# Two-layer hybrid encoder trunk on 8 cores: decay rows, states' second product, PSUM banks and filler matmuls of the output stage

## The chip, the cores and the metric

The kernel runs on the 8 cores of one Trainium2 chip, one sequence of the batch on each core. All cores run the same program, with no exchange between them. The metric is the device time in microseconds of the slowest core.

## The reference

Two layers, each `x <- x + W_out . concat[SSD, differential attention, neighbourhood attention](W_in . RMSNorm(x))`, x of 2048 x 1024 a core. The part that the change touches is the last third of a layer, the output of the SSD branch and the output projection:

```python
scores = einsum('bclhn,bcshn->bhcls', cm, bm) * exp(segsum(a))          # within a chunk of 128
y_diag = einsum('bhcls,bcshp->bclhp', scores, x)
y_off  = einsum('bclhn,bchpn->bclhp', cm, entering) * exp(a_cs)          # from the states of other chunks
y = y_f + y_b + (dsk[0] + dsk[1])[:, None] * xs                          # forward and backward scan
y = y * silu(z); y = rmsnorm_by_group(y) * norm_w                        # 2 groups of 512
...
x = x + concat([y_ssd, y_diff, y_na]) @ w_out                            # 2048 -> 1024
```

## The kernel before

A layer is six stages with a barrier of all five engines (`barrier`) between them: projections and attention, projections and neighbourhood attention, the convolution with the scan of the states (`cv_*`), and last the **output stage** (`mo_*`). In layer 0 the output stage also makes the next layer's normalised, transposed input (`fuse`: tiles `O.hb`, transposed by PE in L1854, copied to `c.hdnT` by ScalarE in L2037). Each engine runs a list of its own, written out by hand; counting semaphores tie the lists together. PE is TensorE, DVE VectorE, ACT ScalarE, POOL GpSimd, and SP issues most DMAs.

The output stage goes through 32 **units** (`NU`): a chunk of 128 tokens times one of the two head groups (512 columns). For unit u the engines do this:

- `mo_A` (L1792): four matmuls with 32 rows of contraction into banks 0 to 3 make the exponents of the decays from `S.wT` and the decay rows `c.Rr`, which SP fetches from `csp_d` (L1749, four small DMAs a chunk). DVE picks the upper or lower triangle (L1915, two halves), ACT takes the exponential (L2006), DVE multiplies by the scores `S.G` into `S.Mt` (L1930, "M"). `mo_A(u + 2)` waits half by half for M of unit u + 1, as the banks are the same.
- PE makes the **states' first product** (L1829, bank 6), which DVE scales into `S.ya` (L1910); then eight small matmuls of M with the inputs `S.Xb` (L1837 and L1842, "Y", bank 5); then the **states' second product** (L1846), bank 6 again, so it waits for `m_ya`; DVE scales it into `S.yb` (L1922). POOL adds `ya` and `yb` (L1984); in the next unit DVE adds Y (L1907), POOL multiplies by the gate (L1979), ACT squares and scales (L2045, L2033), PE transposes (L1869), ACT copies (L2020).
- PE does one **half of the output projection** of a token tile, five units late (`LAG = 5`): 16 matmuls of 512 columns into bank 4 (`mo_out`, L1811), eight behind the first product and eight behind Y. The first of them waits until DVE has added the half before to x out of the same bank (L1898, `o_add`). There are 32 such halves, in u = 5 to 36; units 32 to 36 have nothing else on PE but the last transposes.

PE's list for a unit, in order: first product, 8 projection matmuls, t3 and Y, second product, the transposes of the next layer's input (every other unit, layer 0), 8 projection matmuls, `mo_A(u + 2)`, the transposes of unit u - 2. DVE's list for a unit: L1898 (half of the unit before), L1907, L1910, L1915 twice, L1922, L1930 twice, and in every other unit of layer 0 L1937 (`O.hb`).

At the stage's head SP issues, after the barrier, the norm weights (layer 0), then for chunk 0 the decay rows, the inputs `xs` (L1753), the states (L1757), and the same for chunk 1. ACT's first instructions (L2000) and POOL's (L1947) wait for `xs`; ACT's exponentials come behind L2000 on its list. At its end each engine goes to the barrier in front of the next layer's projections (L521), whose weights' last two quarters POOL loads once the last projection halves are done.

Of the kernel before, what the change touches and what calls it, by code (L numbers as in the profile page):

```python
# [17 lines left out]
NL = 2  # L18
# [507 lines left out]
def q_done(u, tt, j):  # L526
    if u == 2 and tt < 2:
        return 3 * u * NT + 2 * (j - 1) + tt + 1
    return 3 * (u * NT + tt) + j


def prep_pe(c, e, P, u):
# [969 lines left out]
def cv_pe(c, e, l):  # L1502
    S = c.S
    for tb in range(4):
        cv_proj(c, e, l, 0, tb, -1)
    for T in range(NSLOT):
        n, s = T // 8, T % 8
        if n + 1 < NCH and s < 4:
            cv_proj(c, e, l, n + 1, s, T)
        elif n < NCH and s >= 4:  # L1510
            cv_conv(c, e, l, n, s - 4, T)
        else:
            cv_state_pe(c, e, l, T)
        if G_at(T) is not None:
            cv_G(c, e, l, G_at(T))
        if T == 15:
            U = l * NUN + 2
            for i in range(4):
                e.wait_ge(c.c_ev, 4 * (U - 1) + i + 1)
                for j in range(8):  # L1520
                    tt = (i % 2) * 8 + j
                    t = e.transpose(c.bank(OUT[i]).bitcast(BF16)[:, j * 128:(j + 1) * 128],
                                    S.BT[i // 2][:, tt * 128:(tt + 1) * 128], c.ident)
                t.then_inc(c.c_out, 1)


def cv_pre(c, e, l, n, tb):
# [157 lines left out]
def cv_sp(c, e, l):  # L1685
    S = c.S
    for i in range(2):
        e.wait_ge(c.n_st[i], 16 * (l + 1) * 8)
    for i in range(4):
        e.wait_ge(c.z_st[i], 16 * 8 * (l + 1))  # L1690
    e.dma_start(out=S.snT, in_=c.ssd_norm_w[l:l + 1, :].rearrange("o (k p) -> p (o k)", p=128),
                allow_slow_non_contiguous=True).then_inc(c.w_sn, 16)
    e.dma_start(out=S.cbx, in_=c.conv_b[l:l + 1, 0:1024].partition_broadcast(128)).then_inc(c.w_sn, 16)
    for T in range(NSLOT):
        n, s = T // 8, T % 8
        j = ws_at(T)
        if j is not None:
            if j >= 2:
                e.wait_ge(c.w_os, 16 * l + j - 1)
            e.dma_start(out=S.ws[j % 2], in_=c.w_out[l, j // 2 * 128:(j // 2 + 1) * 128, (j % 2) * 512:(j % 2) * 512 + 512]  # L1700
                        ).then_inc(c.w_s[j % 2], 16)
        if step_at(T) and (step_at(T)[1] % 4 == 3 or step_at(T)[1] == NST - 1):
            cv_store(c, e, l, *step_at(T))
        if n < NCH and s >= 4 and CONV[n][0] == "x":
            x, i = CONV[n][2], s - 4
            e.wait_ge(c.c_ev, 4 * (l * NUN + conv_unit(n)) + i + 1)
            e.dma_start(out=c.xs_d[i * 4:(i + 1) * 4, :, x * 128:(x + 1) * 128].rearrange("t p c -> p t c"),
                        in_=S.xst[x % 3][:, i * 4:(i + 1) * 4, :]).then_inc(c.c_xst[x % 3], 16)
    for x in (5, 6, 7):
        e.wait_ge(c.c_xst[x % 3], xst_loads(l, x))  # L1710
    for d in range(2):
        for i in range(2):
            e.wait_ge(c.b_st[d][i], 16 * 8 * (l + 1))
# [9 lines left out]
NU = 2 * NT  # L1723
LAG = 5
# [11 lines left out]
    return (m // 2, m % 2) if 0 <= m < NU else None  # L1736


def mo_sp(c, e, l, xsrc, xdst):
    S, O = c.S, c.O  # L1740
    if l + 1 < NL:
        e.dma_start(out=O.nwb, in_=c.norm_w[l + 1:l + 2, :].partition_broadcast(128)).then_inc(c.o_nw, 16)
    for ci in range(NT + 5):
        if ci < NT:
            U = l * NU + 2 * ci
            if ci >= 2:
                e.wait_ge(c.m_A, 2 * (U - 2))
            for q in range(4):
                e.dma_start(out=c.Rr[ci % 2][32 * q + 24:32 * q + 27, :], in_=c.csp_d[ci, q]).then_inc(c.m_R[ci % 2], 16)  # L1749
            if ci >= 3:  # L1750
                e.wait_ge(c.m_Xb, U - 4)
                e.wait_ge(c.m_t3, U - 4)
            e.dma_start(out=S.xs[ci % 3], in_=c.xs_d[ci]).then_inc(c.m_xs[ci % 3], 16)  # L1753
            if ci >= 3:
                e.wait_ge(c.m_yo2, U - 4)
            for d in range(2):
                e.dma_start(out=S.Sc[ci % 3][:, d, :], in_=c.s_d[d][ci]).then_inc(c.m_Sc[ci % 3], 16)  # L1757
        if 1 <= ci < NT + 1:
            cz = ci - 1
            if cz >= 2:  # L1760
                e.wait_ge(c.m_yz, l * NU + 2 * (cz - 1))
            e.dma_start(out=S.sz[cz % 2], in_=c.sz_d[cz]).then_inc(c.m_sz[cz % 2], 16)
# [30 lines left out]
        t.then_inc(c.m_A, 1)  # L1793


def mo_out(c, e, l, tt, n, ks):
    S, O = c.S, c.O
    T = l * NT + tt
    if ks[0] == 0:
        if T + n >= 1:  # L1800
            e.wait_ge(c.o_add, 2 * T + n)
        if n == 0:
            e.wait_ge(c.m_ys, l * NU + 2 * tt + 2)
            e.wait_ge(c.o_y[tt // 2 % 2], 16 * (4 * l + tt // 4 + 1))
        if tt == 0 and n == 0:
            e.wait_ge(c.w_os, 16 * (l + 1))
            for j in (2, 3):
                e.wait_ge(c.w_o[j], 16 * (l + 1))
    for k in ks:
        lhs = S.yst[(2 * tt + k // 4) % 6][:, k % 4, :] if k < 8 else O.yt[tt // 2 % 2][:, k - 8, (tt % 2) * 128:(tt % 2) * 128 + 128]  # L1810
        t = e.matmul(c.bank(4), lhs, c.Wo[:, k, n * 512:(n + 1) * 512], start=(k == 0), stop=(k == 15))  # L1811
    if ks[-1] == 15:
        t.then_inc(c.o_mm, 1)


def mo_pe(c, e, l):
# [4 lines left out]
    for u in range(NU + 10):  # L1821
# [7 lines left out]
            e.matmul(c.bank(6), S.CT[g][:, tok], S.Sc[ci % 3][:, 0, g * 512:(g + 1) * 512]).then_inc(c.m_yo1, 1)  # L1829
        if out_half(u):  # L1830
            mo_out(c, e, l, *out_half(u), range(8))
        if u < NU:
            Y = c.bank(5)
            e.wait_ge(c.m_t3, U + 1)
            if u >= 1:
# [6 lines left out]
                t = e.matmul(Y[:, h * 64:(h + 1) * 64], S.Mt[u % 2][:, h, :], S.Xb[u % 3][:, h * 64:(h + 1) * 64],  # L1842
                             start=False, stop=True, skip_group_check=True)
            t.then_inc(c.m_Y, 1)
            e.wait_ge(c.m_ya, U + 1)
            e.matmul(c.bank(6), S.CT[g][:, tok], S.Sc[ci % 3][:, 1, g * 512:(g + 1) * 512]).then_inc(c.m_yo2, 1)  # L1846
        tt = hdn_tile(u - 1)
        if fuse and tt is not None:
            e.wait_ge(c.o_hb, tt + 1)
# [5 lines left out]
            t.then_inc(c.o_tr, 1)  # L1855
        if out_half(u):
            mo_out(c, e, l, *out_half(u), range(8, 16))
        if u + 2 < NU:
            mo_A(c, e, l, u + 2)
        if 2 <= u < NU + 2:  # L1860
# [18 lines left out]
def mo_dve(c, e, l):  # L1879
    S, O = c.S, c.O  # L1880
    fuse = l + 1 < NL
    if fuse:
        e.wait_ge(c.o_nw, 16)
    for u in range(-1, NU + 9):
        ci, g = u // 2, u % 2
        U = l * NU + u
# [1 line left out]
        if out_half(u - 1):  # L1888
            tt, n = out_half(u - 1)
            T = l * NT + tt  # L1890
            if n == 0:
                e.wait_ge(c.o_x[tt % 2], 16 * (8 * l + tt // 2 + 1))
                if tt >= 2:
                    e.wait_ge(c.o_st[tt % 2], 16 * (8 * l + tt // 2))
                    if fuse:
                        e.wait_ge(c.o_sq, tt - 1)
            e.wait_ge(c.o_mm, 2 * T + n + 1)
            e.tensor_tensor(out=O.ot[tt % 2][:, n * 512:(n + 1) * 512], in0=c.bank(4), in1=O.xt[tt % 2][:, n * 512:(n + 1) * 512],  # L1898
                            op=ALU.add).then_inc(c.o_add, 1)
        p = u - 1  # L1900
        if 0 <= p < NU:
# [30 lines left out]
        tt = hdn_tile(u)  # L1932
        if fuse and tt is not None:
            e.wait_ge(c.o_rs, tt + 1)
            if tt >= 2:
                e.wait_ge(c.o_tr, tt - 1)
            e.scalar_tensor_tensor(out=O.hb[tt % 2], in0=O.ot[tt % 2], scalar=O.ss[:, tt:tt + 1], in1=O.nwb,  # L1937
                                   op0=ALU.mult, op1=ALU.mult).then_inc(c.o_hb, 1)
# [339 lines left out]
```

## Time and profile before

| | |
|---|---|
| three runs | 2306.46, 2404.91 (median), 2519.14 us |
| profiled execution | 2304.7 us; span of the slowest core (core 2) 2303.1 us; the cores span 2289.2 to 2303.1 us |
| busy, share of the span | PE 87%, ACT 65%, DVE 59%, PE weight loads 48%, POOL 40% |
| output stage of layer 0 (core 2) | from about 943 to about 1189 us |
| output stage of layer 1 (core 2) | from about 2087 us to the end |

A busy share is an average over stages with different limits, so what follows is read from the two output stages alone. All times are of core 2, in us from the start of its span. A matmul's record is longer than the distance to the next one, as matmuls overlap; distances between starts are what counts.

### The profile page before, as it was taken

Reading aid. Unit: us, or ns where it says so; the run is one execution under the profiler, and the core shown is the slowest. Engines: PE = TensorE matmul, PEld = TensorE weight load, DVE = VectorE, ACT = ScalarE, POOL = GpSimd, SP = SyncE. Lnnn points to the kernel's source line nnn. Section 1 sums busy time; section 2 is a strip of 40 time slices with the busy share of each in tenths; the row PEclk is TensorE's granted clock in tenths of the full one; section 3 lists DMA queues with packets and bytes.
Section 4 is the critical chain, followed back from the end, with each engine's and each line's share of the span. In section 5 each row is a group of like instructions: output and inputs, shape, how many; then the busy total and the mean of one; then the engine's idle time right before and its main releaser. Section 6 shows DMA issues by size and latency. Waiting matters only on the chain.

```text
span 2303.1 us, 50640 instructions; the slowest of 8 cores (2289.2 to 2303.1 us)
## 1 busy us (share of the span) xinstructions
PE 1998.5 (87%) x16127; PEld 1110.8 (48%) x16308; DVE 1365.2 (59%) x2090; ACT 1500.2 (65%) x2266; POOL 918.2 (40%) x911
## 2 busy tenths in 40 slices
PE   2997999799788998588879989997998889985998
PEld 0454666455455465234334456664545555642443
DVE  2674454446688166688835635444566871666885
ACT  1567999656677466567633489995556865665663
POOL 2783110145311255377717711002452112544774
PEclk8998999899799999699999989998997999995999
DMA  9115000100643675596650050001007426655774
GB/s 180 49 38 76 11 9 11 36 4 6 133 142 117 129 165 146 160 264 217 194 114 1 1 79 9 11 11 36 1 8 167 140 103 122 163 151 174 248 261 147
DMA packets 198469, 232.06 MB, mean 101 GB/s; under 512 B 42812, under 2 KB 152380, under 8 KB 196168
## 3 DMA queue, kind: packets, MB, share of 16 engines
q1 hardware_dynamic: 147688, 196.17, 27.0%
q0 software_dynamic: 50528, 32.64, 11.0%
q8 instruction: 143, 2.34, 0.4%
q14 instruction: 110, 0.90, 0.1%
HBM read 185.65 MB, written 75.76 MB: 114 GB/s over the span
## 4 chain that ended last, share of the span: by engine, by line
PE 66%; DVE 11%; issue 9%; ACT 7%; DMA 3%; POOL 2%; another core or an unknown queue 1%; DVEq 0%; SPq 0%; ACTq 0%; POOLq 0%
PE psall L521 18%; PE psall L783 12%; PE psall L770 7%; PE psall L1433 6%; PE psall L1811 5%; PE psall L953 3%; PE psall L1459 3%; PE psall L932 2%; DVE arena L1930 2%; DMA arena<-w_in 2%; ACT arena L1043 2%; DVE arena L1071 2%; PE psall L1478 2%; PE psall L1452 1%; DVE psall L1915 1%
## 5 line engine op out<-in xcount | busy, mean ns | idle before, releaser
L521 PE MATMUL psall<-arena 128*128 128x512 bf16 x1994 | 463.2, 388 | 51.5 <-DMA arena<-w_in 31.7
L816 ACT ACTIVATE arena<-psall 128x1024 bf16<-128x1024 f32 x512 | 476.4, 1053 | 16.8 <-PE psall L770 16.4
L783 PE MATMUL psall<-arena 128*128 128x129 bf16 x4096 | 334.9, 223 | 9.7 <-DVE arena L843 5.0
L521 PEld LDWEIGHTS psall<-arena 128*128 128x128 bf16 x2048 | 200.0, 99 | 290.8 <-issue 72.0
L783 PEld LDWEIGHTS psall<-arena 128*128 128x128 bf16 x4096 | 237.3, 98 | 136.8 <-issue 132.2
L1811 PE MATMUL psall<-arena 128*128 128x512 bf16 x1008 | 243.9, 386 | 30.3 <-DVE arena L1898 23.9
L1071 DVE TENSOR_TENSOR arena<-arena 128x640 bf16<-128x640 f32 (+1 forms) x256 | 195.2, 795 | 44.9 <-ACT arena L1043 40.7
L770 PE MATMUL psall<-arena 64*128 64x512 bf16 x1024 | 202.7, 389 | 6.3 <-ACT arena L816 3.1
L1397 POOL TENSOR_TENSOR arena<-arena 128x512 bf16<-128x512 f32 x128 | 132.1, 1061 | 169.4 <-ACT arena L1550 130.7
L824 POOL TENSOR_SCALAR arena<-arena 128x4 f32<-128x4 f32 x32 | 15.7, 489 | 451.7 <-DVE arena L861 451.7
L692 POOL TENSOR_TENSOR arena<-arena 128x16 f32<-128x16 f32 x64 | 191.8, 2996 | 9.5
L1043 ACT ACTIVATE arena<-psall 128x640 f32<-128x640 f32 (+1 forms) x256 | 167.3, 683 | 24.8 <-PE psall L932 13.6
L1433 PE MATMUL psall<-arena 128*128 128x512 bf16 x744 | 174.1, 382 | 6.5 <-SPq L390 5.1
L570 ACT ACTIVATE arena<-psall 128x1024 f32<-128x1024 f32 x64 | 65.4, 1023 | 160.5 <-PE psall L521 160.4
L1811 PEld LDWEIGHTS psall<-arena 128*128 128x128 bf16 x1024 | 97.3, 99 | 141.2 <-issue 44.2
L1094 POOL TENSOR_TENSOR arena<-arena 128x256 bf16<-128x256 f32 x64 | 56.6, 885 | 257.1 <-DVE arena L1084 257.1
L953 PE MATMUL psall<-arena 128*128 128x512 bf16 x458 | 148.2, 398 | 10.2 <-issue 7.0
L664 DVE TENSOR_REDUCE arena<-arena 128x16 f32<-128x1024 f32 x64 | 77.9, 1219 | 115.9 <-ACT arena L570 115.2
L843 DVE COPY arena<-psall 128x387 f32<-128x387 f32 (+1 forms) x96 | 43.6, 509 | 171.6 <-PE psall L783 171.6
L932 PE MATMUL psall<-arena 64*128 64x128 bf16 x1216 | 118.1, 229 | 26.1 <-ACT arena L1043 23.3
L1627 DVE TENSOR_TENSOR psall<-psall,arena 128x256 f32<-128x256 f32 x224 | 86.2, 427 | 90.3 <-ACT arena L1568 88.7
L639 DVE TENSOR_TENSOR arena<-psall,arena 128x1024 f32<-128x1024 f32 x64 | 78.1, 1220 | 80.7 <-POOL arena L692 80.7
(192 smaller groups left out, 3516.9 us busy)
## 6 DMA issues: line engine op xcount, KB each, us to landing
arena<-x SPq DMA_DIRECT2D x48, 512.0 KB, 5.5
arena<-na_tab SPq DMA_DIRECT2D x16, 1344.0 KB, 6.6
arena<-w_in POOLq DMA_DIRECT2D x20, 1024.0 KB, 19.6
sz_d<-arena SPq DMA_DIRECT2D x64, 256.0 KB, 2.5
xs_d<-arena SPq DMA_DIRECT2D x64, 256.0 KB, 3.4
arena<-xs_d SPq DMA_DIRECT2D x32, 512.0 KB, 4.6
arena<-s_d SPq DMA_DIRECT2D x64, 256.0 KB, 5.1
arena<-sz_d SPq DMA_DIRECT2D x32, 512.0 KB, 5.9
```

What stands on the lines that cost most here:

```text
L521: t = e.matmul(out, c.hdnT[:, k, tt * 128:(tt + 1) * 128], w, start=(k == 0), stop=(k == 7))
L692: e.tensor_tensor(out=ss, in0=ss, in1=bc(c.mhalf, [128, 16]), op=ALU.pow).then_inc(c.q_rs, 1)
L770: t = e.matmul(bank, D.qkT[pr, 4 + h, kt * 128:(kt + 1) * 128], D.qkT[pr, h, qb * 512:(qb + 1) * 512])
L783: t = e.matmul(c.bank(4 + bk)[:, off:off + 129], D.Pt[i % 3][:, a * 128:(a + 1) * 128], D.V[:, kt, h, :], start=(kt == 0 and off == 0), st ...
L816: e.activation(out=D.Pt[i % 3], in_=c.psall[:, (i % 2) * 1024:(i % 2 + 1) * 1024], func=AF.Exp).then_inc(c.a_P, 1)
L932: t = e.matmul(c.psall[:, o:o + 128], N.qkT[pr, 4 + hh // 2, kb * 128:(kb + 1) * 128], N.qkT[pr, hh // 2, i * 128:(i + 1) * 128])
L953: t = e.matmul(z_bank(c, m), c.hdnT[:, k, tt * 128:(tt + 1) * 128], c.Wz[g][:, k, :], start=(k == 0), stop=(k == 7))
L1043: e.activation(out=N.Tb[n % 3][:, 0:nb * 128], in_=c.psall[:, (n % 2) * 1024:(n % 2) * 1024 + nb * 128], func=AF.Exp).then_inc(c.n_T, 1)
L1071: e.tensor_tensor(out=N.Pb[n % 3][:, 0:nb * 128], in0=N.Tb[n % 3][:, 0:nb * 128], in1=N.tab[hh % 2][:, base * 128:(base + nb) * 128], op=A ...
L1397: e.tensor_tensor(out=S.Xd[d][j][:, :, (x % 2) * 128:(x % 2) * 128 + 128].rearrange("p t (h c) -> p t h c", c=64), in0=S.xst[x % 3][:, 4 * ...
L1433: t = e.matmul(c.bank(tb % 2), cv_w(c, n)[:, k, :], c.hdnT[:, k, tb * 512:(tb + 1) * 512], start=(k == 0), stop=(k == 7))
L1811: t = e.matmul(c.bank(4), lhs, c.Wo[:, k, n * 512:(n + 1) * 512], start=(k == 0), stop=(k == 15))
```

## The change

Four edits, all around the output stage, in both layers:

1. SP issues the decay rows of chunks 0 and 1 at the end of the convolution stage, in front of the barrier (`mo_rows` in `cv_sp`); in the output stage only chunks 2 and up. The norm weights are issued behind chunk 2's states, and DVE waits for them at the first `O.hb` and no longer at the head of its list.
2. The states' second product stands in front of t3 and Y on PE's list, with its wait for `m_ya`.
3. The last four halves of the projection (m = 28 to 31, u = 33 to 36) alternate between bank 0 and bank 4, and each waits for one addition less.
4. Filler matmuls (identity times identity, 512 columns, bank 4, the result is not used): 14 at the end of PE's list for the convolution stage, and five in each of the two places where the projection's eights would be, in units 0 to 4.

```diff
+def fill(c, e, bank, n):
+    for _ in range(n):
+        e.matmul(bank.rearrange("p (a b) -> p a b", b=128), c.ident, bc(c.ident.unsqueeze(1), [128, 4, 128]))
 def cv_pe(c, e, l):
...
+    fill(c, e, c.bank(4), 14)
 def cv_sp(c, e, l):
...
+    e.wait_ge(c.s_rind, 32 * (l + 1))
+    for ci in range(2):
+        mo_rows(c, e, ci)
     for x in (5, 6, 7):
         e.wait_ge(c.c_xst[x % 3], xst_loads(l, x))
...
+def mo_rows(c, e, ci):
+    for q in range(4):
+        e.dma_start(out=c.Rr[ci % 2][32 * q + 24:32 * q + 27, :], in_=c.csp_d[ci, q]).then_inc(c.m_R[ci % 2], 16)
 def mo_sp(c, e, l, xsrc, xdst):
     S, O = c.S, c.O
-    if l + 1 < NL:
-        e.dma_start(out=O.nwb, in_=c.norm_w[l + 1:l + 2, :].partition_broadcast(128)).then_inc(c.o_nw, 16)
...
             if ci >= 2:
                 e.wait_ge(c.m_A, 2 * (U - 2))
-            for q in range(4):
-                e.dma_start(out=c.Rr[ci % 2][32 * q + 24:32 * q + 27, :], in_=c.csp_d[ci, q]).then_inc(c.m_R[ci % 2], 16)
+                mo_rows(c, e, ci)
...
+            if ci == 2 and l + 1 < NL:
+                e.dma_start(out=O.nwb, in_=c.norm_w[l + 1:l + 2, :].partition_broadcast(128)).then_inc(c.o_nw, 16)
...
+def out_bank(c, m):
+    return c.bank(0 if m > NU - LAG and (m - NU + LAG) % 2 else 4)
 def mo_out(c, e, l, tt, n, ks):
+    m = 2 * tt + n
     if ks[0] == 0:
         if T + n >= 1:
-            e.wait_ge(c.o_add, 2 * T + n)
+            e.wait_ge(c.o_add, 2 * T + n - (1 if m > NU - LAG else 0))
...
-        t = e.matmul(c.bank(4), lhs, c.Wo[:, k, n * 512:(n + 1) * 512], start=(k == 0), stop=(k == 15))
+        t = e.matmul(out_bank(c, m), lhs, c.Wo[:, k, n * 512:(n + 1) * 512], start=(k == 0), stop=(k == 15))
 def mo_pe(c, e, l):
...
         if out_half(u):
             mo_out(c, e, l, *out_half(u), range(8))
+        elif u < LAG:
+            fill(c, e, c.bank(4), 5)
         if u < NU:
+            e.wait_ge(c.m_ya, U + 1)
+            e.matmul(c.bank(6), S.CT[g][:, tok], S.Sc[ci % 3][:, 1, g * 512:(g + 1) * 512]).then_inc(c.m_yo2, 1)
             Y = c.bank(5)
...
             t.then_inc(c.m_Y, 1)
-            e.wait_ge(c.m_ya, U + 1)
-            e.matmul(c.bank(6), S.CT[g][:, tok], S.Sc[ci % 3][:, 1, g * 512:(g + 1) * 512]).then_inc(c.m_yo2, 1)
...
         if out_half(u):
             mo_out(c, e, l, *out_half(u), range(8, 16))
+        elif u < LAG:
+            fill(c, e, c.bank(4), 5)
 def mo_dve(c, e, l):
-    if fuse:
-        e.wait_ge(c.o_nw, 16)
...
-            e.tensor_tensor(out=O.ot[tt % 2][:, n * 512:(n + 1) * 512], in0=c.bank(4), in1=O.xt[tt % 2][:, n * 512:(n + 1) * 512],
+            e.tensor_tensor(out=O.ot[tt % 2][:, n * 512:(n + 1) * 512], in0=out_bank(c, 2 * tt + n), in1=O.xt[tt % 2][:, n * 512:(n + 1) * 512],
...
+            if tt == 0:
+                e.wait_ge(c.o_nw, 16)
```

## Rows read from the trace of the kernel before

**Rows 1.** Windows: busy us (instructions) by engine, PE's granted clock, DMA share, GB/s

```profile
core 2: us, PE busy (x) PEld busy (x) DVE busy (x) ACT busy (x) POOL busy (x), PEclk, DMA share, GB/s
1000.00:1150.00 150.00, 130.94 (x883) 61.66 (x898) 130.30 (x198) 103.73 (x196) 119.24 (x142) 0.98 0.72 223
...
2132.00:2260.00 128.00, 123.09 (x788) 55.87 (x802) 113.70 (x184) 80.56 (x161) 96.21 (x115) 1.00 0.79 257
```

**Rows 2.** Timeline, layer 0, from convolution to output stage: start, length, instruction [idle before, releaser]

```profile
932.05 7.86 SPq L1681 DMA_DIRECT2D s_d<-arena  x4
...
938.77 0.38 PE L1498 MATMUL psall<-arena 128*128 128x128 bf16 x4
...
942.54 0.43 DVE L1672 TENSOR_TENSOR arena<-arena 128x256 f32<-128x256 f32 x1
943.08 0.34 SPq L1742 DMA_DIRECT2D arena<-norm_w  x1
...
944.76 0.35 SPq L1753 DMA_DIRECT2D arena<-xs_d  x1
...
950.49 1.15 ACT L2000 ACTIVATE arena<-arena 128x512 bf16<-128x512 f32 x2 [10.64 <-DMA arena<-xs_d]
```

**Rows 3.** Timeline, layer 1, the same place

```profile
2083.14 0.59 PE L1498 MATMUL psall<-arena 128*128 128x128 bf16 x4
...
2086.84 0.42 DVE L1672 TENSOR_TENSOR arena<-arena 128x256 f32<-128x256 f32 x1
...
2088.63 0.35 SPq L1753 DMA_DIRECT2D arena<-xs_d  x1
...
2093.15 1.15 ACT L2000 ACTIVATE arena<-arena 128x512 bf16<-128x512 f32 x2 [8.74 <-DMA arena<-xs_d]
```

**Rows 4.** Timeline of PE, layer 0, units 0 to 5

```profile
959.55 1.21 PE L1792 MATMUL psall<-arena 32*128 32x512 bf16 x4 [2.48 <-DVE arena L1930]
...
964.63 1.21 PE L1792 MATMUL psall<-arena 32*128 32x512 bf16 x4 [1.80 <-DVE arena L1930]
...
982.69 3.62 PE L1811 MATMUL psall<-arena 128*128 128x512 bf16 x8
...
987.18 1.89 PE L1811 MATMUL psall<-arena 128*128 128x512 bf16 x8
```

**Rows 5.** Timeline, layer 0, two steady units, the second one with L1937

```profile
1045.90 0.68 DVE L1898 TENSOR_TENSOR arena<-psall,arena 128x512 f32<-128x512 f32 x1
...
1046.98 1.89 PE L1811 MATMUL psall<-arena 128*128 128x512 bf16 x8 [1.21 <-DVE arena L1898]
...
1051.81 0.69 DVE L1898 TENSOR_TENSOR arena<-psall,arena 128x512 f32<-128x512 f32 x1 [0.22 <-PE psall L1811]
...
1052.65 1.89 PE L1811 MATMUL psall<-arena 128*128 128x512 bf16 x8
...
1055.38 0.69 DVE L1922 TENSOR_TENSOR arena<-psall,arena 128x512 f32<-128x512 f32 x1 [0.48 <-PE psall L1846]
...
1058.49 0.68 DVE L1898 TENSOR_TENSOR arena<-psall,arena 128x512 f32<-128x512 f32 x1
```

**Rows 6.** Timeline, layer 1, one steady unit

```profile
2198.84 1.89 PE L1811 MATMUL psall<-arena 128*128 128x512 bf16 x8
...
2200.57 0.38 PE L1837 MATMUL psall<-arena 128*128 128x512 bf16 x1
...
2201.02 0.38 PE L1846 MATMUL psall<-arena 128*128 128x512 bf16 x1
...
2204.45 1.89 PE L1811 MATMUL psall<-arena 128*128 128x512 bf16 x8
```

**Rows 7.** Chain of waits that ended last, layer 0: start, length, what

```profile
1036.95 0.45 PE psall L1854 x8
...
1072.10 3.42 PE psall L1811 x8
```

**Rows 8.** Timelines of PE: behind layer 0's stage; the last half of layer 1

```profile
1189.56 10.69 PE L521 MATMUL psall<-arena 128*128 128x512 bf16 x35 [2.74 <-SPq L390]
...
2295.53 3.61 PE L1811 MATMUL psall<-arena 128*128 128x512 bf16 x16 [0.94 <-DVE arena L1898]
```

## The prediction

> **What bounds the kernel now.** I read the windows of the two output stages first, then the timeline around the place of each edit, and the chain of waits last. The windows show two different stages. In layer 0, PE and DVE are both busy for 131 and 130 of 150 us; in layer 1 PE is busy for 123 of 128 us and DVE for 114 [rows 1]. So layer 0 has a loop through both engines and layer 1 is close to PE's own list. The granted clock in these windows is 0.98 and 1.00, that is nearly all at 2.4 GHz.
>
> The profiled execution took 2304.7 us, which is 4.2% under the median of the three runs shown and beside the lowest (2306.46). My sum is made against 2304.7, and the forecast is for an execution like it.
>
> **Part 1, the head of the stage.** In layer 0 the barrier opens when DVE ends at 942.97; SP's first issue is at 943.08, `xs` is issued at 944.76 and ACT's first instruction starts at 950.49, released by `xs` [rows 2]. ACT's exponentials stand behind it, so everything waits for `xs` and not for the decay rows: making the rows early gains nothing by itself, moving `xs` forward does. With norm weights and rows gone from the queue, `xs` is issued at 943.1, 1.68 us sooner. The load took 5.7 us here, behind the norm weights, and 4.5 us in layer 1, where there are none [rows 2, 3]. The gain is thus 1.7 to 2.9 us; I take 2.3, the middle. In layer 1 `xs` would be issued at about 2087.4 and not 2088.63: 1.25 us [rows 3].
>
> Cost on SP's queue in front of the barrier: the last store of states is issued by 939.9 [rows 2], and eight small issues take about 8 x 0.3 = 2.5 us (the distance 943.08 to 944.76 holds one other issue and four of them). SP gets there at 942.4 and DVE opens the barrier at 943.0: hidden by 0.6 us; without that cover it would cost itself. Moving the norm weights behind chunk 2's states puts one issue of 0.34 us into the SP queue there, with the gate's load behind it, which nobody waits for yet; the first `O.hb` is several units later.
>
> Cost of the 14 fillers in front of the barrier: PE has nothing from 939.15 on [rows 2]. At 2.4 GHz a 512-column matmul takes 1.73/8 = 0.216 us (the distance of the two blocks of [rows 6]), so 3.0 us: hidden, 942.2 against 943.0. At 1.2 GHz it takes 3.41/8 = 0.426 us [rows 4] and 14 take 6.0 us. In layer 1 the clock is down there: four small matmuls take 0.59 us and not 0.38 [rows 2, 3]. The fillers would end between 2086.7 and 2089.7, the barrier opens at 2087.3 now. I take a clock that rises halfway: 0.8 us later. Part 1 is 2.3 + 1.25 - 0.8 = **2.8 us**, bounds 0 and 4.2.
>
> **Part 2, units 0 to 4 and the clock.** After the head's pause PE runs at 1.2 GHz, and a unit takes 5.08 us (start of one `mo_A` to the next), of which PE sits idle for 1.80 waiting for M [rows 4]: 3.28 us of work, a loop through PE, DVE and ACT. The clock is still down when the projection starts in unit 5: its first eight take 3.4 us, and 4.5 us after their start it is up and eight take 1.8 [rows 4]. Ten fillers cost 4.3 us at the low level, so a unit becomes 3.28 + 4.3 = 7.6 us as long as the clock is down: 2.5 us lost a unit. At the high level they cost 2.2 us, PE's own work halves to about 1.7, and 3.9 us fit under the loop, which itself gets shorter by what `mo_A` and the first product save, 0.4 to 0.6 us a unit. Since the clock rose within 4.5 us once PE had full work, I take a filled unit 0 as cold and the units behind it as mostly warm. Per layer: unit 0 loses 1.8 (part of the fillers lie in the wait for M), units 1 to 4 gain 0.45 each, 1.8, and unit 5's first eight gain 3.4 - 1.7 = 1.7 us (less in layer 1, where I take 1.3). Sum of both layers **3.0 us**. Bounds: +6 (unit 0 free) and -8 (in each layer unit 1 cold too, and no gain in unit 5).
>
> **Part 3, the second product.** In the steady units DVE waits at L1922 for the second product, 0.48 us in the unit shown [rows 5]. The product comes 2201.02 - 2200.57 = 0.45 us sooner in front of t3 and Y [rows 6]. DVE would be ready at 1055.38 - 0.48 = 1054.90, so of the 0.45 nearly all counts. The new wait for `m_ya` has behind it Y and the whole rest of PE's list. L1910 ends about 1.9 us after L1898 starts (three DVE operations at 0.6 to 0.7), and the eight matmuls in front end 0.84 + 1.73 = 2.57 us after it (1051.81 to 1052.65, plus eight) [rows 5, 6]: clear by some 0.3 to 0.6 us.
>
> Layer 0 goes in pairs of units of 12.59 us: 5.91 for the one with the transposes, 6.68 for the one with L1937 [rows 5]. In the first DVE waited for PE (0.22 us in front of the second L1898), so PE's list is the limit and nothing is gained. In the second, L1898 follows L1937 with no wait: DVE's chain is the limit and the gain is 0.44 us. From u = 8 to 31 there are 12 such pairs: 5.3 us, and about 1.0 for units 5 to 7, together 6.3.
>
> Layer 1 takes 5.61 us a unit [rows 6]. PE's list with no stall is 1052.65 - 1046.98 = 5.67 less the 0.45 us of the transposes, which layer 1 doesn't have: 5.22 [rows 5, 7]. Up to 0.39 us a unit, if DVE keeps ahead; its own operations add up to about 4.9. I take 0.37 x 26 = 9.6 us. Part 3 is **15.9 us**, bounds 8 (half) and 17.
>
> **Part 4, the tail.** In u = 33 to 36 PE waits for the addition between halves, 0.94 us in the row shown, 0.72 to 1.16 in the others, plus some 0.15 us of overlap lost each [rows 8]. With two banks each half only waits for the addition before the last, long done, so four gaps of about 1.08 us go: 4.3 a layer. In layer 1 the end of the kernel follows: last addition and store. In layer 0 the barrier behind the stage is opened by SP, which waits for the last store, and that follows the last addition [rows 8]. Part 4 is **8.7 us**; late next would be in layer 0 the weights' third quarter, whose load only moves up by three of the gaps: bound 6.5, upper bound 9.
>
> Sum: 2.8 + 3.0 + 15.9 + 8.7 = 30.4, and 2304.7 - 30.4 = **2274 us**, 1.3% faster.
>
> **The rivals.**
> *A. Another wait takes the second product's place*: parts 1, 2 and 4 as above, part 3 gives 2 us and not 15.9. For it: POOL is busy for 119 of 150 us in layer 0, and the DMA share is 0.79 in layer 1 [rows 1]. Against: neither is full, and the gains need 4 to 7%. 2288 us.
> *B. The fillers keep a cold PE busy*: all five units of both layers at 7.6 us and the barriers late by 2.1 and 2.4 us. Cost against before 2 x 5 x 2.4 + 4.5 - 3.5 = 25, gain 24.6: 2305 us. Against it is the rise after a busy stretch in [rows 4].
> *C. Head and first units give nothing*, since ACT waits for `xs` whatever is ahead and fillers give back what they gain: 2304.7 - 24.6 = 2280 us. This is the case where these edits don't do what they say.
> *D. Slower: the clock swings in the steady units.* It fell once in a steady pair of layer 0: eight matmuls at 1072.10 took 3.42 us and not 1.73 [rows 7], after repeated pauses of 1.21 us [rows 5]. Each such fall costs 1.7 us. The change leaves these pauses in place and adds one more wait to PE's list (for `m_ya`). If this brought a fall in each of the 27 pairs of both layers, it would cost 46 us: 2304.7 - 28 + 46 = 2323 us. It decides from about 17 falls on.
> The Trainium skill, "TensorE: Matmul & The Clock Gate", section "A second HAM failure mode: psum-queue depth-cycling", describes this: short idle times between groups of matmuls that work through PSUM banks can let the clock swing between its two levels. By that rule 2323 us would be the result. The trace agrees only for layer 0 and seldom (mean clock 0.98).
>
> **How the numbers follow.** Chances: forecast 0.62, A 0.15, C 0.10, B 0.08, D 0.05. Bounds of the parts taken together give 0 + (-8) + 8 + 6.5 = 6.5 us of gain and 4.2 + 6 + 17 + 9 = 36 us; the second would be joined by 3 to 4 us if the falls of layer 0 went. The low end is 2304.7 - 42 = 2262. The high end is 2302, which takes in A, C and most of B's way. Faster by over 2% (about what a measurement of this kernel can tell from no change) means under 2259 us: 0.06. Slower by over 2% needs far more than D: 0.02. Within 2%: 0.92.
>
> **What would show it.** `xs` issued within 0.2 us of the barrier's opening, and L2000 2 to 3 us sooner; PE at 2.4 GHz in unit 5's first eight in both layers; units 1 to 4 at 4.6 to 4.9 us; L1922's waits for L1846 at 0.1 us or less; 12.15 us a pair in layer 0 and 5.2 to 5.3 us a unit in layer 1; no idle time ahead of the last four halves. I am wrong if PE shows a new idle time in front of L1846, if DVE waits for POOL (L1984) in front of L1907, if units 1 to 4 take 7 us, or if the first matmul behind layer 0's stage doesn't move by 4 us relative to the last unit.

## The result, and the profile after

The changed kernel takes 2274.89 us (median of 4 runs, 2273.76 to 2304.98), and the kernel before 2357.14 us over its four runs (2306.46, 2309.38, 2404.91, 2519.14). Some executions of either kernel are disturbed, with a lower granted clock on some cores, and take longer; every ratio and every single time below is of undisturbed ones alone. Their ratio is **0.986, interval [0.984, 0.988]: 1.4% faster**. The profiled execution of the changed kernel took 2275.4 us, that of the kernel before 2304.7: 29.3 us less, where the sum of the prediction was 30.4.

The windows of the two steady stretches, of core 1 (the slowest, span 2273.8 us), answer to [rows 1]:

```profile
core 1: us, PE busy (x) PEld busy (x) DVE busy (x) ACT busy (x) POOL busy (x), PEclk, DMA share, GB/s
1000.00:1140.00 140.00, 122.60 (x863) 57.51 (x863) 128.34 (x191) 99.00 (x188) 113.95 (x135) 1.00 0.77 230
2132.00:2230.00 98.00, 97.23 (x642) 43.98 (x640) 91.28 (x148) 64.65 (x130) 77.21 (x92) 1.00 0.82 271
```

Layer 1 is now PE's list and little else: 97.2 of 98 us busy, where it was 123 of 128. In layer 0 DVE went from 87% to 92% of the window (part of it is time in which one of its instructions stands beside POOL, see e12), and the granted clock from 0.98 to 1.00.

A kernel of eight cores with spans up to 14 us apart can't be read from one core, so I summed six stretches of each output stage on every core and took the mean of the eight. **Head**: from DVE's last instruction in front of the barrier to ACT's first L2022 (L2000 before). **Units 0 to 4**: from there to the first matmul of the projection. **First halves**: to the third addition (L1918, before L1898). **Steady**: to the 27th. **Tail**: to the 32nd, the last. **Behind**: from the last addition of layer 0 to the first matmul of layer 1 (L521). Means in us:

| kernel | layer 0: head, units 0-4, first halves, steady, tail, behind | layer 1: head, units 0-4, first halves, steady, tail |
|---|---|---|
| before | 7.30, 32.20, 17.64, 155.84, 24.13, 8.75 | 5.67, 32.20, 17.02, 134.24, 23.22 |
| changed | 4.83, 30.46, 15.04, 150.40, 19.71, 9.69 | 4.91, 30.67, 15.04, 127.99, 18.82 |
| changed, run again | 4.75, 30.60, 15.04, 150.41, 19.71, 9.15 | 4.89, 30.84, 15.05, 127.98, 18.82 |

Two executions of the same kernel agree within 0.2 us everywhere but "behind" (0.5), so a stretch shows differences that the total can't. Kernels whose lists are the same in a stretch scatter more: over the experiments below the head takes 4.73 to 4.97 us in layer 0 and 4.50 to 5.16 in layer 1, and layer 0's steady part 149.87 to 150.85. The stages give 16.7 us in layer 0, 14.9 in layer 1, and 0.9 (0.4 in the run again) is lost behind layer 0: 30.7 us.

The head and the first units of layer 0, timeline of core 1 (start, length, instruction), for [rows 2] and [rows 4]:

```profile
937.98 0.38 PE L1503 MATMUL psall<-arena 128*128 128x128 bf16 x4
938.20 3.18 PE L534 MATMUL psall<-arena 128*128 128x512 bf16 x14
939.20 3.02 SPq L1750 DMA_DIRECT2D arena<-csp_d  x8
941.74 0.42 DVE L1678 TENSOR_TENSOR arena<-arena 128x256 f32<-128x256 f32 x1
942.77 0.35 SPq L1764 DMA_DIRECT2D arena<-xs_d  x1
948.04 1.15 ACT L2022 ACTIVATE arena<-arena 128x512 bf16<-128x512 f32 x2 [8.99 <-DMA arena<-xs_d]
...
952.02 1.20 PE L1805 MATMUL psall<-arena 32*128 32x512 bf16 x4 [8.42 <-DVE arena L1950]
953.56 2.23 PE L534 MATMUL psall<-arena 128*128 128x512 bf16 x5
956.30 1.24 PE L534 MATMUL psall<-arena 128*128 128x512 bf16 x5
957.55 0.39 PE L1805 MATMUL psall<-arena 32*128 32x512 bf16 x2
...
962.20 0.39 PE L1805 MATMUL psall<-arena 32*128 32x512 bf16 x2 [0.45 <-DVE arena L1950]
...
978.23 1.89 PE L1829 MATMUL psall<-arena 128*128 128x512 bf16 x8
```

The eight decay rows end on SP at 942.22, after DVE at 942.16, and `xs` is issued 0.61 us behind DVE's end, where SP's first issue came 0.11 us behind it in [rows 2]: SP has become the last at this barrier, by little. The first five fillers of unit 0 take 2.23 us and the next five 1.24: the clock rises to 2.4 GHz inside unit 0, which takes 957.55 - 952.02 = 5.5 us; the next takes 4.65. The eights of unit 5 at 978.23 are at 2.4 GHz, where they took 3.62 us in [rows 4].

### The profile page after: what moved, and what is told of

Its sections match the earlier page's. It is cut to its first block, busy times and chain, and to the rows that moved or that the text cites. A ratio compares the mean times of both kernels' runs of the same rounds, so it can differ in the third digit from the quotient of the medians.

```text
span 2273.8 us, 51079 instructions; the slowest of 8 cores (2260.3 to 2273.8 us)
## 1 busy us (share of the span) xinstructions
PE 2019.6 (89%) x16436; PEld 1113.2 (49%) x16436; DVE 1367.9 (60%) x2090; ACT 1500.7 (66%) x2266; POOL 917.4 (40%) x911
## 4 chain that ended last, share of the span: by engine, by line
PE 74%; issue 7%; ACT 6%; DVE 6%; DMA 4%; POOL 2%; SPq 1%; ACTq 0%; POOLq 0%; DVEq 0%; another core or an unknown queue 0%
PE psall L521 18%; PE psall L788 12%; PE psall L1829 9%; PE psall L775 7%; PE psall L1438 6%; PE psall L958 4%; PE psall L937 3%; PE psall L1464 3%; DMA arena<-w_in 2%; ACT arena L1048 2%; PE psall L1483 2%; PE psall L1457 2%; ACT arena L821 1%; PE psall L1805 1%; PE psall L566 1%
## 5 line engine op out<-in xcount | busy, mean ns | idle before, releaser
L521 PE MATMUL psall<-arena 128*128 128x512 bf16 x2048 | 466.9, 387 | 48.7 <-DMA arena<-w_in 26.9
L821 ACT ACTIVATE arena<-psall 128x1024 bf16<-128x1024 f32 x512 | 476.4, 1050 | 16.6 <-PE psall L775 16.1
L521 PEld LDWEIGHTS psall<-arena 128*128 128x128 bf16 x2048 | 199.8, 99 | 290.1 <-issue 71.0
L1829 PE MATMUL psall<-arena 128*128 128x512 bf16 x1024 | 239.8, 379 | 21.5 <-DVE arena L1918 19.3
L1438 PE MATMUL psall<-arena 128*128 128x512 bf16 x768 | 180.2, 384 | 5.0 <-SPq L390 5.0
L958 PE MATMUL psall<-arena 128*128 128x512 bf16 x512 | 160.9, 399 | 0.9 <-ACT arena L1060 0.9
```

The source lines that it names most:

```text
L521: t = e.matmul(out, c.hdnT[:, k, tt * 128:(tt + 1) * 128], w, start=(k == 0), stop=(k == 7))
L821: e.activation(out=D.Pt[i % 3], in_=c.psall[:, (i % 2) * 1024:(i % 2 + 1) * 1024], func=AF.Exp).then_inc(c.a_P, 1)
L958: t = e.matmul(z_bank(c, m), c.hdnT[:, k, tt * 128:(tt + 1) * 128], c.Wz[g][:, k, :], start=(k == 0), stop=(k == 7))
L1438: t = e.matmul(c.bank(tb % 2), cv_w(c, n)[:, k, :], c.hdnT[:, k, tb * 512:(tb + 1) * 512], start=(k == 0), stop=(k == 7))
L1829: t = e.matmul(out_bank(c, m), lhs, c.Wo[:, k, n * 512:(n + 1) * 512], start=(k == 0), stop=(k == 15))
```

## The experiments

Each is the changed kernel with one edit, unless it says otherwise. Ratios are against the kernel before, on the same chip; the stretches come from the profiled execution of each. The first six take parts back, whole or in pieces.

**The product back behind Y (e1).** The edit in words:

```diff
-  wait m_ya; second product (L1854)        # in front of t3 and Y
   t3; Y
+  wait m_ya; second product                # behind them
```

> Second product behind Y again, all else as in the changed kernel. If moving it is what shortened the steady units: from the third to the 27th addition layer 0 goes back from about 150.4 to 155.6 us and layer 1 from 128.0 to 134.2, and the time from 2275 to about 2287. If the higher clock or the fillers had done it, both stretches stay and the time stays at 2275.

Ratio 0.993 [0.990, 0.996], lowest run 2285.3 us. In layer 0 units 0-4, first halves and steady part got longer by 0.82, 0.67 and 6.05 us, in layer 1 by 0.63, 0.64 and 6.19: 15.0 us together. Part of it is the clock: the steady stretch of layer 0 has its falls to 1.2 GHz back, as on core 6 (timeline, a projection eight):

```profile
1056.63 3.56 PE L1829 MATMUL psall<-arena 128*128 128x512 bf16 x8 [1.27 <-ACT arena L2042]
```

The mean clock of 1000 to 1140 us is 0.96 to 0.99 by core here, 0.97 to 0.99 in the kernel before and 0.99 to 1.00 in the changed one. Counted from the granted clock in layer 0's steady stretch, a core has 2.5 falls here on average and 2.1 in the kernel before, but 0.4 in the changed kernel, and 0.1 to 0.9 in every other experiment, all of which have the product in front. So it is the product's place that took the falls away, and not the fillers (0.4 without those of units 0 to 4, e3).

**One bank for the last halves (e2).**

```diff
-    return c.bank(0 if m > NU - LAG and (m - NU + LAG) % 2 else 4)
+    return c.bank(4)
-            e.wait_ge(c.o_add, 2 * T + n - (1 if m > NU - LAG else 0))
+            e.wait_ge(c.o_add, 2 * T + n)
```

> Last four halves in bank 4 alone, with the old waits. If the gaps in front of them were the cost: from the 27th to the last addition 19.7 us become 24.1 in layer 0 and 18.8 become 23.2 in layer 1, 8.8 us in all. If the closer weight loads of layer 0 gave some back behind the last addition, the barrier there comes about 1 us sooner after it, and the whole is 7.8 us slower, 2283.

Ratio 0.990 [0.987, 0.993]. The tails take 24.14 and 23.22 us, as in the kernel before: the part is worth 4.4 us a layer. The matmuls wait again, timeline of PE, core 1:

```profile
2264.76 3.61 PE L1829 MATMUL psall<-arena 128*128 128x512 bf16 x16 [1.16 <-DVE arena L1918]
...
2269.32 3.61 PE L1829 MATMUL psall<-arena 128*128 128x512 bf16 x16 [0.94 <-DVE arena L1918]
```

where the changed kernel (same view, its core 1) waits once and then runs through:

```profile
2251.99 3.61 PE L1829 MATMUL psall<-arena 128*128 128x512 bf16 x16 [0.72 <-DVE arena L1918]
2255.67 3.62 PE L1829 MATMUL psall<-arena 128*128 128x512 bf16 x16
2259.34 10.52 PE L1829 MATMUL psall<-arena 128*128 128x512 bf16 x48
```

**No fillers in units 0 to 4 (e3).**

```diff
-        elif u < LAG:
-            fill(c, e, c.bank(4), 5)       # both places
```

> No fillers in units 0 to 4, the 14 in front of the barrier stay. If the unit fillers raise the clock: PE at 1.2 GHz until unit 5, from ACT's first instruction to the first projection matmul 32.2 us and not 30.6, the next three units 2.0 to 2.5 us longer, 4 us a layer, 2283. If the 14 in front of the barrier are what keeps the clock up: no difference.

Ratio 0.991 [0.988, 0.994]. Units 0-4 take 32.2 us in both layers and the first halves 16.8 and 16.5: the fillers are worth 3.5 us in layer 0 and 3.0 in layer 1, 6.5 together. With the product behind Y they are worth less, as the four kernels show together (us, layer 0 / layer 1):

| | units 0 to 4 | first halves |
|---|---|---|
| neither (before) | 32.20 / 32.20 | 17.64 / 17.02 |
| product in front alone (e3) | 32.21 / 32.20 | 16.76 / 16.51 |
| fillers alone (e1) | 31.28 / 31.30 | 15.71 / 15.68 |
| both (changed) | 30.46 / 30.67 | 15.04 / 15.04 |

In units 0 to 4 the product in front gains nothing without fillers, and 0.6 to 0.8 us with them.

**Fillers in unit 0 alone (e10).**

```diff
-        elif u < LAG:
+        elif u < 1:                        # both places
```

> Five plus five fillers in unit 0 alone, none in units 1 to 4. If units 1 to 4 need them to stay at 2.4 GHz: the clock falls again before unit 5, ACT's first instruction to the first projection matmul is 31 to 32 us, and unit 5's first eight run partly at 1.2 GHz (third addition 1 to 2 us later than 15.04). If one busy unit is enough: 30.5 and 15.04 as with all of them.

2281.8 us; units 0-4 take 32.4 and 32.5 us and the first halves 16.7 and 16.6, so nothing of the 6.5 us is kept. Timeline of PE, core 1:

```profile
956.70 0.38 PE L1854 MATMUL psall<-arena 128*128 128x512 bf16 x1 [0.95 <-DVE arena L1930]
961.34 0.59 PE L1854 MATMUL psall<-arena 128*128 128x512 bf16 x1 [0.95 <-DVE arena L1930]
...
976.72 3.62 PE L1829 MATMUL psall<-arena 128*128 128x512 bf16 x8
981.14 1.89 PE L1829 MATMUL psall<-arena 128*128 128x512 bf16 x8
```

Two things are seen. The clock, high in unit 1 at 956.70 (0.38 us a matmul), is down again in unit 2 at 961.34 (0.59) and the projection starts at 1.2 GHz. And with nothing between the first product and the second, PE waits 0.95 us in each unit for DVE's scaling of the first (L1930): the moved product brings a wait of its own in units 0 to 4, and the fillers fill it. Of what the fillers bring, one share is in the first halves (1.5 to 1.7 us a layer), the other, 1.5 to 1.8 us, in units 0 to 4. That the wait is why the product alone gains nothing there fits the table above; how much of the second share is this wait and how much the faster clock isn't shown.

**No 14 fillers in front of the barrier (e6).**

```diff
-    fill(c, e, c.bank(4), 14)
```

> Without the 14 fillers in front of the barrier. My reading: PE is idle for 8 us between its first and second mo_A, so they keep nothing warm where it counts: no difference (within 0.5 us a layer) up to unit 5. Rival: the clock rises later in unit 0 and ACT's first instruction to first projection matmul takes 1 to 2 us longer a layer.

Ratio 0.987 [0.982, 0.991], 2271.3 and 2271.5 us. Layer 0's steady part is 0.5 us shorter, "behind" 0.6 and layer 1's head 0.4, all within the scatter given above or that of "behind" (8.9 to 9.7 us over the kernels that keep the loads), and no other stretch differs by over 0.4. The 14 show neither a gain nor the loss of 0.8 us that I had put down: PE is idle for 8.42 us behind them [the row at 952.02], and in front they lie beside DVE.

**Decay rows back behind the barrier (e4).**

```diff
-    e.wait_ge(c.s_rind, 32 * (l + 1))     # in cv_sp, with the rows of chunks 0 and 1
-    for ci in range(2):
-        mo_rows(c, e, ci)
+            mo_rows(c, e, ci)              # for every chunk, in mo_sp
```

> Decay rows behind the barrier again, the norm weights still behind chunk 2. My reading: ACT waits for xs, so only the place of xs in SP's queue counts; with the rows in front it is issued 1.3 us later, but SP reaches the barrier some 0.5 us sooner: 0.8 us a layer slower, 2276.5. Rival (the rows themselves or the norm weights' traffic hold the head): over 2 us a layer if the rows, 0 if the norm weights were all of it.

The heads take 5.91 and 5.67 us, 1.08 and 0.76 more than in the changed kernel. In layer 0 that is still 1.39 us less than before: so much came from the norm weights alone, and the rest from the rows. The total (2273.1 us) doesn't resolve so small a difference.

**Decay rows earlier still (e7).**

```diff
+        if T == 40:                        # in cv_sp's loop, ahead of the last stores of states
+            e.wait_ge(c.s_rind, 32 * (l + 1))
+            for ci in range(2):
+                mo_rows(c, e, ci)          # and no longer behind the loop
```

> The eight issues of decay rows in the middle of the convolution stage (slot 40) and no longer at its end. If SP with its 3.0 us of issues is last at the barrier: it opens 0.4 to 0.6 us sooner after DVE's last instruction in each layer, and ACT starts as much sooner; 2274. If DVE is last at the barrier: no difference.

Ratio 0.987 [0.983, 0.992]; heads 4.61 and 4.54 us, 0.2 and 0.4 less. That is hardly outside the scatter; but e9 below, which has the rows early too (and no 14 fillers), gives 4.39 and 4.25. The eight issues did end last at the barrier, but by a little.

**The wait for the addition put last (e5).** In layer 1 the changed kernel's units did not all take the same time. Timeline of PE, core 1, the first eights of four successive units:

```profile
2113.34 1.89 PE L1829 MATMUL psall<-arena 128*128 128x512 bf16 x8
...
2118.78 1.89 PE L1829 MATMUL psall<-arena 128*128 128x512 bf16 x8
...
2124.00 1.89 PE L1829 MATMUL psall<-arena 128*128 128x512 bf16 x8
...
2129.43 1.89 PE L1829 MATMUL psall<-arena 128*128 128x512 bf16 x8
```

The distances are 5.44, 5.22 and 5.43 us. Only the eights that begin a token tile have two more waits (for `yst` and for `yT`) behind the one for the addition, both met long before. The edit keeps all three and changes their order:

```diff
-        if T + n >= 1:                     # ahead of the waits for m_ys and o_y
-            e.wait_ge(c.o_add, ...)
+        if T + n >= 1:                     # behind them
+            e.wait_ge(c.o_add, ...)
```

> On PE's list the wait for the addition (o_add) stands behind those for the transposed inputs and no longer ahead of them; same waits, other order. In layer 1 units alternate between 5.22 and 5.44 us, the longer ones being those with the three waits. If the two waits behind o_add cost their time after it is met: units of 5.22 all through, 128.0 becomes about 125.5 us, and layer 0's pairs shorten by 0.2 us (150 to 147.7); 2270. If one of the inputs is really late in these units: no difference.

The same rows of this kernel:

```profile
2110.99 1.89 PE L1829 MATMUL psall<-arena 128*128 128x512 bf16 x8
...
2116.21 1.89 PE L1829 MATMUL psall<-arena 128*128 128x512 bf16 x8
...
2121.43 1.89 PE L1829 MATMUL psall<-arena 128*128 128x512 bf16 x8
...
2126.66 1.89 PE L1829 MATMUL psall<-arena 128*128 128x512 bf16 x8
```

5.22 or 5.23 us each, and layer 1's steady part takes 125.5 us instead of 128.0, as expected. The total is too scattered to show it (0.986 [0.980, 0.992], lowest run 2267.3 us). In layer 0, where I expected 147.7 us, it took 149.8, 0.6 less and not 2.7, which is no more than the scatter: something else bounds the pair there.

**A short sum of `ya` and `yb` (e12).** In layer 0 the pair of units took 12.40 us, not the 12.15 forecast. DVE's L1959 (L1937 before, the copy for the next layer's input) takes 1.68 us, and POOL's sum L2006 runs when it starts. Timeline of core 1, changed kernel:

```profile
1013.92 1.89 PE L1829 MATMUL psall<-arena 128*128 128x512 bf16 x8 [1.37 <-DVE arena L1918]
...
1023.00 1.26 POOL L2006 TENSOR_TENSOR arena<-arena 128x512 f32<-128x512 f32 x1
1023.67 1.68 DVE L1959 SCALAR_TENSOR_TENSOR arena<-arena 128x1024 bf16<-128x1024 f32 x1
1025.28 0.68 DVE L1918 TENSOR_TENSOR arena<-psall,arena 128x512 f32<-128x512 f32 x1
1026.31 1.89 PE L1829 MATMUL psall<-arena 128*128 128x512 bf16 x8 [1.36 <-DVE arena L1918]
```

POOL ends at 1024.26, DVE at 1025.35, 1.09 us later. In e5 both start at other times, and the distance is the same:

```profile
1017.90 1.27 POOL L2006 TENSOR_TENSOR arena<-arena 128x512 f32<-128x512 f32 x1
1018.36 1.90 DVE L1959 SCALAR_TENSOR_TENSOR arena<-arena 128x1024 bf16<-128x1024 f32 x1
```

1019.17 and 1020.26: again 1.09 us. The kernel before has it too, with less overlap (timeline of core 2):

```profile
1056.22 1.27 POOL L1984 TENSOR_TENSOR arena<-arena 128x512 f32<-128x512 f32 x1 [0.15 <-DVE arena L1922]
1057.18 1.38 DVE L1937 SCALAR_TENSOR_TENSOR arena<-arena 128x1024 bf16<-128x1024 f32 x1
```

So L1959 seems to stand until POOL's instruction is over. The test cuts that instruction down in layer 0, to 8 of its 512 columns. It leaves out the rest of the sum of the two scan directions, so its time stands for the mechanism and not for a usable kernel.

```diff
-            e.tensor_tensor(out=S.ya[u % 2], in0=S.ya[u % 2], in1=S.yb, op=ALU.add)
+            q = slice(0, 8) if fuse else slice(0, 512)
+            e.tensor_tensor(out=S.ya[u % 2][:, q], in0=S.ya[u % 2][:, q], in1=S.yb[:, q], op=ALU.add)
```

> POOL's addition of ya and yb (L2006) in layer 0 on 8 of 512 columns only: leaves most of the states' part out of layer 0's result. L1959 on DVE takes 1.68 us where L2006 runs beside it, and 1.38 in the kernel before. If POOL's work beside it is what slows it: L1959 1.3 to 1.4 us, pairs 12.0 to 12.1 us and no longer 12.40, third to 27th addition of layer 0 about 146 us. If it is slow for another reason: 1.68 and 150 stay.

Timeline of core 1 (POOL's sum is L2007 here), two pairs:

```profile
1009.55 1.89 PE L1829 MATMUL psall<-arena 128*128 128x512 bf16 x8 [0.96 <-DVE arena L1918]
...
1018.64 0.21 POOL L2007 TENSOR_TENSOR arena<-arena 128x8 f32<-128x8 f32 x1
1019.31 1.27 DVE L1959 SCALAR_TENSOR_TENSOR arena<-arena 128x1024 bf16<-128x1024 f32 x1
...
1033.53 1.89 PE L1829 MATMUL psall<-arena 128*128 128x512 bf16 x8 [0.96 <-DVE arena L1918]
```

L1959 takes 1.27 us, the pair 23.98 / 2 = 11.99, the steady part 145.4 us instead of 150.4; the kernel took 2269.2 us. The wait for POOL is what the layer-0 pair lost.

**The weights' loads behind the last addition (e8).** Behind layer 0 the barrier opened 0.4 to 0.9 us later after the last addition than before. Timeline of core 1, changed kernel, against [rows 8]:

```profile
1148.85 15.05 SPq L1790 DMA_DIRECT2D x<-arena  x3
...
1161.58 0.96 POOL L492 DMA_DIRECT2D arena<-w_in  x1 [0.84 <-issue]
1162.82 0.69 DVE L1918 TENSOR_TENSOR arena<-psall,arena 128x512 f32<-128x512 f32 x1 [0.63 <-PE psall L1829]
1163.28 0.88 POOL L492 DMA_DIRECT2D arena<-w_in  x1 [0.74 <-PE psall L1829]
...
1173.89 10.52 PE L521 MATMUL psall<-arena 128*128 128x512 bf16 x40 [4.69 <-SPq L390]
```

POOL issues two loads of 1 MB, one just ahead of the last addition and one beside it, 1.7 us apart (2.8 in the kernel before), while SP's last store of x, for which it waits at the barrier, is still to come. The edit holds both loads until the addition is done:

```diff
-                e.wait_ge(c.o_mm, 2 * (l * NT + NT) + j - 3)
+                e.wait_ge(c.o_add, 2 * (l * NT + NT))
```

> POOL's two 1 MB loads of layer 1's weights wait for the last addition of layer 0. If they lie in the way of the last store of x1, that SP waits for at the barrier: last addition to first matmul of layer 1 falls from 9.7 to 7 to 8 us, but the first matmuls then wait for the third quarter of the weights, and the total gains 0 to 1.5 us. If the store is held by something else: 9.7 us stays and the total is the same or 1.5 us slower.

"Behind" falls to 8.30 us on every core, and so the loads did hold the barrier up; that it is the store which they hold is the reading that fits, and that the closer loads are why the changed kernel loses more here than the kernel before is argued and not shown. (With one bank, e2, it is 8.9 us.) But the gain is paid back. Timeline of PE, core 1:

```profile
1170.26 10.08 PE L521 MATMUL psall<-arena 128*128 128x512 bf16 x40 [1.41 <-ACTq L390]
...
1188.73 3.57 PE L521 MATMUL psall<-arena 128*128 128x512 bf16 x8 [5.66 <-DMA arena<-w_in]
```

The matmuls wait for the late weights, 1.4 to 5.7 us on five of the eight cores. 2275.4 us, ratio 0.988 [0.984, 0.993]: no gain.

**The wait last, rows earlier, no 14 fillers (e9),** that is e5, e7 and e6 in one kernel, beside **the changed kernel again (e11)** on the same chip. The edit in words:

```diff
-    fill(c, e, c.bank(4), 14)             # e6
+        if T == 40: mo_rows of chunks 0, 1   # e7, and not behind the loop
+        if T + n >= 1: e.wait_ge(c.o_add, ...)    # e5, behind the waits for m_ys and o_y
```

> The changed kernel with the wait for the addition last (e5), decay rows in the middle of the convolution stage (e7) and without the 14 fillers (e6). If the three add up as their stretches say: layer 0 about 0.8 us and layer 1 about 3 us shorter than the changed kernel, 2270 to 2271. If they take from each other: 2273 or more.

> The changed kernel once more, beside e9 on one chip: 2273 to 2276, for the distance between the two.

e9: 0.985 [0.983, 0.986], 2267.2, 2271.6 and 2272.0 us. e11: 0.987 [0.986, 0.989], 2273.4 to 2278.6 us. The intervals overlap a little, so the ratios alone don't settle it; layer 1's stretches point the same way: steady part 125.4 us against 128.0, head 0.6 shorter, 3.5 us in all where 3 were expected. In layer 0 the head is 0.4 us shorter, but the steady part 0.4 longer, with a fall of the clock on seven cores, where the changed kernel has one on three; the 0.8 us expected there did not come. The medians are 5 us apart (2271.6 and 2276.7). Whether e9 is also faster than e5 or e6 (2267.3 to 2272.7 us, on another chip) isn't shown.

## Why the prediction came out as it did, step by step

**The total.** 2274 us, 1.3% under the profiled execution of 2304.7, against 2274.9 and a ratio of 0.986: direction and size of the gain held. What it must not be read against is the median of the three runs shown, 2404.91 us: that would make it 5.4% faster, and 1.4% was measured. The base chosen, 2304.7, is where the runs behind the ratios lie (2300 to 2309 us for the kernel before, here and beside the experiments).

The terms were less good than their sum, and that the sum came out is in part luck. **The step that failed is the size of part 3**: DVE's chain in layer 0 was to give 0.44 us a pair of units, and gave 0.2 (12.40 us and not 12.15), as L1959 ran into POOL's sum; layer 1 was to give 0.37 us a unit and gave 0.26, as two waits stood behind the one for the addition. What stood in for the missing 3 us or so of layer 0 was the clock, whose falls went from 2.1 to 0.4 a core; the prediction had that only as a possible extra above its upper bound. Part 2 was mis-sized the other way, at its unit 0. By stretches, parts 2 and 3 together gave 19.5 us (forecast 18.9), part 1 3.2 (2.8), part 4 8.8 (8.7), and 0.9 was lost behind layer 0 (nothing was put down for that): 30.7 against 30.4.

**Part 1**, forecast 2.8, measured 2.47 + 0.76 = 3.2 us. In layer 0 the gain of `xs` came about as forecast (2.47 us, forecast 2.3): it was SP's first issue behind the barrier, and L2022 started 5.27 us after it (942.77 to 948.04). In layer 1 it was 0.76 and not 1.25. Two terms were wrong and nearly cancel. The 14 fillers show no cost beyond the scatter where I took 0.8 (e6). The rows were said to be hidden on SP by 0.6 us, eight issues in 2.5 us; here they took 3.02, `xs` left 0.61 us behind DVE's end and not 0.11, and e7 and e9 show 0.2 to 0.7 us a layer lost so.

**Part 2**, forecast 3.0, measured by taking it back 6.5 us (e3), and 5.1 with the product behind Y (the kernel before against e1). The mis-sized term is unit 0: 1.8 us lost a layer was forecast, and it takes 5.5 us against 5.08, 0.45 lost. The clock rises within the unit instead of at its end. Units 1 to 4 at 4.64 to 4.87 us, and unit 5's eights at 2.4 GHz, are as forecast. But 1.4 of the 6.5 us are there only with the product in front, which my sum doesn't have: without fillers the moved product stands 0.95 us for L1930 (e10) and gains nothing in units 0 to 4. So parts 2 and 3 aren't independent. Rival B, fillers that keep a cold PE busy, would have needed units of 7.6 us; C needed none of this gain. Both are ruled out.

**Part 3**, forecast 15.9, measured by taking it back 15.0 us (e1; 13.2 without the unit fillers, the kernel before against e3), with the shares wrong:
- Layer 1: 0.37 us a unit forecast, 0.26 measured (134.24 - 127.99 over 24 units). The rest is the order of three waits, 0.22 us in every other unit; with the order changed the forecast unit of 5.22 us is there (e5).
- Layer 0: 12.15 us a pair forecast, 12.40 measured: some 0.2 us a pair saved and not 0.44, about 2.4 us of the 5.3. My argument let DVE's chain shorten and left out that it would meet POOL's sum. In the kernel before, L1937 took 1.38 us; in the changed one L1959 takes 1.68, for it comes earlier and waits for POOL. With the sum short, it takes 1.27 and the pair 11.99 (e12). That is rival A, another wait in the product's place, true for layer 0 alone. The Trainium skill, "SBUF — State Buffer", section "Who interferes with whom", gives a reason: a DVE instruction with two inputs in SBUF contends with a GpSimd instruction that reads SBUF, and the port pair they share is locked. The trace agrees in that L1959 stands while POOL's sum runs, with 1.07 to 1.09 us from POOL's end to DVE's in three kernels.
- What filled the gap in layer 0 is rival D with its sign turned. I counted falls of the clock as a risk, and their going only as 3 to 4 us on top of the upper bound. They were there before, two or three a core in the steady stretch, and most went with the change (none on five cores, one on three): the steady part gained 5.4 us, of which about 2.4 are shorter pairs; the other 3.0 answer to 1.75 falls fewer at 1.7 us. With the product back they return (e1). By the rule of the Trainium skill named under D ("TensorE: Matmul & The Clock Gate", section "A second HAM failure mode: psum-queue depth-cycling") the short pauses would let the clock swing in any of these kernels; the trace agrees for the kernel before and for e1, and hardly for the changed kernel, whose pause of 1.37 us in a pair is no shorter than the 1.21 and 1.27 shown of those. That the product's place decides is shown (2.1 and 2.5 falls a core with it behind Y, 0.1 to 0.9 with it in front); what about that place holds the clock up stays open.

**Part 4**, forecast 8.7, measured 4.42 + 4.40 = 8.8 us (e2). Not foreseen was the give-back behind it, 0.4 to 0.9 us in layer 0, which I read as the last store sharing its time with the weights' loads. I had looked there for the weights' load as what comes late next, and it is: e8 pays 1.4 to 5.7 us for it on five cores as soon as the loads move back.

**The signs named beforehand** that failed: 12.15 us a pair; 5.2 to 5.3 us in every unit of layer 1 (every other one takes 5.44); `xs` issued within 0.2 us of the barrier's opening (0.61 behind DVE's end); DVE's waits for the second product at 0.1 us or less (0.24 to 0.33 in every other unit of both layers); DVE standing beside POOL, though at L1959 and not ahead of L1927. The first matmul behind layer 0's stage moved by 3.5 us relative to the last units (4.0 in the run again), where 4 were named.

## What to carry to other kernels

When an instruction is moved earlier on one engine, look at what runs on its neighbours at the new time: a DVE operation that reads two inputs from SBUF can lose to a POOL operation what the move won. A sum of separate gains is to be tested part by part: here it came out though its largest part was mis-sized. Where an engine has several waits in a row, put the one that is met last at the end of the list. Fillers paid here as they lasted through the whole thin stretch and lay where the engine would wait anyway; in one unit of five they bought nothing.

## What the runs showed of the hardware

- Two waits already met, behind the one that ends last, delayed the eight matmuls by 0.22 us; in front of it they cost nothing (e5, layer 1).
- A SCALAR_TENSOR_TENSOR of 128x1024 f32 took 1.27 us with POOL's sum cut short (e12), and 1.38, 1.68 and 1.90 us beside the whole sum, each time ending 1.07 to 1.09 us after POOL's instruction (the kernel before, the changed kernel, e5).
- With fillers in units 0 to 4 PE stood at 2.4 GHz through units 1 to 4; with those of unit 0 alone it was at 1.2 GHz again in unit 2 (e10).
- Moving one matmul in front of nine others took the falls of the clock in layer 0's steady stretch from 2.1 to 0.4 a core, with no shorter pause in PE's list; each fall cost about 1.7 us (the changed kernel, e1).
- Two 1 MB loads that POOL issued around the last addition held the barrier up: 8.30 us from addition to the next matmul with the loads behind it, 9.15 and 9.69 with them beside it (e8).
- SP's issue of eight small loads took 2.55 us on one core and 3.02 on another, of the same program.
